# Hybrid attention layer on eight cores: a key copy made by VectorE, six places for cached values, later input splits and gates' rows ahead of a store

## Chip, cores and metric

One Trainium2 chip, one program on all 8 of its cores. A time is the device time of the slowest core in microseconds (us), less is better. All eight cores run the same instructions on different data.

## What is computed

One inference step of a decoder layer with two parallel head groups, for a prompt of 2048 positions and 8 sampled sequences of 8 new positions each, which look back on a paged cache of 8192 positions:

```python
p  = x @ w_in                      # columns: q | k | v | gate logits | pooling channels
qc = cumsum(log_sigmoid(f + b_f))  # over positions; for the sampled rows the cached sums go ahead
s  = q @ k.T * 64**-0.5 + qc[:, None] - kc[None, :]      # 8 heads of 64, causal
att = softmax(s) @ v
mix = concat([att, pool(u) @ w_pool * pool_scale]) @ w_out
x1 = layer_norm(2**0.25 * x + mix)
x2 = layer_norm(2**0.25 * x1 + conv_ffn(x1))
```

Outputs are x2 for prompt and samples, the new keys, values and gates, and the last rows that pooling and convolution need. Everything is float32; the kernel splits each operand of a product into a high part, rounded to fp32r, and the rest, and makes three passes (high by high, high by rest, rest by high).

## The kernel before

Core c owns 256 positions of the prompt (258 columns with two more ahead of them) and one sampled sequence. It needs keys and values of all earlier positions and works them out itself, from a window of 2048 positions in eight groups of 256. Three stages follow one another, each with its own function: `stage_project` (names with A_ in the trace), `stage_attention` (B_) and `stage_ffn` (C_). Every engine has its own list of instructions, written out by hand; semaphores tie the lists together.

**Projection.** The work is a list of 60 items, `ITEMS` (line 171): item (gi, j) is, for j < 4, half of the values of a tile of group gi, for j >= 4 a block of its keys. Each is three passes of TensorE over eight slices of the input. The last twelve items stand in another order, ending with (7, 7). All engines run through this list, and the work on the sampled sequence is spread over it: in items 0 to 24 the cached keys (batches, `key_batches`, line 176), then the softmax over 8192 cached positions, from item 31 on the cached values (32 of them, each 128 rows by 1024, `value_taus`, line 183).

- *Cached values.* GpSimd gathers value u (lines 1144 to 1174) into one of the four places of `cache`, which it also used for the cached keys: `load % RING`. It waits until the product of the value four earlier is done (`pv_done`). ScalarE rounds the place to `cv_hi`, a ring of three (`values_high`, line 718); VectorE writes the rest over the raw values (`values_rest`, line 970); TensorE multiplies with both (`times_v`, line 533, products on lines 541 and 542).
- *Inputs.* SyncE loads the input of group gi + 2 when group gi is done (`load_x`). ScalarE rounds it in two halves (`x_round`, line 621) and VectorE takes the rests (`x_rest`), for group gi + 1 in the items of group gi that `X_AT` names (line 174): j = 3 and 5, and in group 6 j = 3 and 4. Within an item both engines first split the item's own result, then probabilities, then values (ScalarE: input before values; VectorE: input last, line 1127).
- *Gates.* At the end the gate sums are stored to HBM as rows `sc_aug` by four stores (line 430, `aug_stored`). The attention stage reads them as extra rows of keys and queries, so that a product adds them to the logits. Keys go to HBM by `store_k` (line 400), once for every two blocks; the last store is that of item (7, 7), at line 403.

**Attention.** Logits of a head are keys by queries, in 8 steps of two key tiles of 128; 8 heads make 64 steps. In step t TensorE makes a first set of logits (kind 1, for the maximum) and, 15 steps later (`LAG`), the same logits again with the maximum put in as rows (kind 2, for the exponentials); 19 steps later come the products with values. The logits go through three banks of PSUM. `ka` holds the high part of a head's keys twice, in its two halves of 64 partitions, `kb` the rest and the gate rows; there are three key buffers (`KB`), head h in buffer h mod 3. SyncE loads them by halves of 1024 keys (`load_k`, line 1259) as soon as the second logits of the head three earlier are done: for heads 0 to 2 the high part once, and GpSimd copies it into the other half of the partitions (`twin`, line 1620); for heads 3 to 7 the high part is loaded twice (line 1266). Each load counts 16 on `k_in`, on which TensorE waits (line 1340). The first head's keys are loaded ahead (`load_first_keys`, line 1241). In every step VectorE takes the maximum (`maximum`, line 1506), at the end of a head the top of it (line 1525), and between the steps it takes out and normalises the heads that are done (`take_out`, `normalise`). GpSimd takes the rests of the exponentials (line 1611).

Between the stages SyncE's list is: the gate stores, the last key store, the second half of the first head's keys (two loads), a wait for the gate stores, then three small loads of gate rows:

```python
load_first_keys(1)
sp.wait_ge(keep["stores"]["aug_stored"], stores["aug_stored"])
load_rows(0, 0)
sp.dma_start(qb[HD:AUG, :, :].bitcast(F32), sc["aug"][:, 0:4, SEQ - QC:]...)
load_rows(0, 1)
sp.wait_ge(keep["last_done"], keep["last_n"])
```

**The rest** (`stage_ffn`): output projection, layer norms and the convolutional feed-forward part.

## Time and profile before

| what | value |
|---|---|
| time, median of 3 runs | 763.24 us (762.84 to 765.26) |
| time of the profiled execution | 758.21 us |
| its span on the slowest core (core 2) | 756.1 us |
| spans of cores 0 to 7 | 746.9, 754.6, 756.1, 745.0, 754.5, 749.6, 754.3, 745.7 us |
| mean granted TensorE clock of cores 0 to 7 | 0.971, 0.969, 0.966, 0.977, 0.975, 0.976, 0.971, 0.975 |

The span is the time from the first to the last instruction of a core, as the hardware profiler saw it in one execution; the time is what the device needed for the whole program. The granted clock is a share of TensorE's full speed. In the rows further down an operation is named by its engine (PE is TensorE's product, DVE VectorE, ACT ScalarE, POOL GpSimd, SPq the DMA queue of SyncE), its line, and what it writes and reads; a bracket tells how long the engine had been idle before it and what ended that.

### The profile page before, as it was taken

What the parts mean: (1) busy time and instruction counts of PE and PEld (TensorE: products, weight loads), DVE (VectorE), ACT (ScalarE), POOL (GpSimd) and SP (SyncE); (2) the same over time, 40 slices, a digit from 0 to 9 for tenths busy, and PEclk for the clock granted to TensorE, in tenths of its full rate; (3) what the DMA queues carried; (4) which work ended last, traced back from release to release, by engine and by line L of the source; (5) the groups of instructions that cost most, each with busy time, mean ns of one, the idle gap of its engine ahead of it and who ended that gap; (6) DMA issues with size and microseconds to landing.
All of it is one profiled execution on the core that took longest, in us unless ns stands there. A gap on an engine that the chain in (4) does not pass through costs nothing. (4 is left out here: it accounts for less than half of the span.)

```text
span 756.1 us, 14168 instructions; the slowest of 8 cores (745.0 to 756.1 us)
## 1 busy us (share of the span) xinstructions
PE 690.6 (91%) x5341; PEld 666.7 (88%) x5341; DVE 491.3 (65%) x864; ACT 378.6 (50%) x728; POOL 291.6 (39%) x408
## 2 busy tenths in 40 slices
PE   3999999999998997998979999969599999999992
PEld 3989999999987996988879999868499999999991
DVE  3656757577657764654736665658879999856515
ACT  4346535443445354412435556745378878755312
POOL 0127222221022332201446666605759776540033
PEclk9999999999999999999989999979799999999997
DMA  8989796775467877828778877052355655336401
GB/s 238 262 212 215 222 266 194 225 210 169 150 181 257 284 216 246 234 74 208 246 213 223 242 188 251 29 178 57 142 164 198 194 171 180 129 123 230 151 2 58
DMA packets 74871, 140.50 MB, mean 186 GB/s; under 512 B 8940, under 2 KB 50444, under 8 KB 74804
## 3 DMA queue, kind: packets, MB, share of 16 engines
q1 hardware_dynamic: 65508, 105.78, 46.4%
q0 software_dynamic: 9296, 33.82, 15.3%
q8 instruction: 43, 0.70, 0.4%
q14 instruction: 24, 0.20, 0.1%
HBM read 115.60 MB, written 23.96 MB: 185 GB/s over the span
## 5 line engine op out<-in xcount | busy, mean ns | idle before, releaser
L146 PE MATMUL C_ps_all<-C_x_hi,C_u_hi 128*128 128x266 f32 x352 | 101.4, 288 | 8.9 <-POOL C_x_lo L2136 8.9
L148 PE MATMUL C_ps_all<-C_x_hi,C_u_lo 128*128 128x266 f32 x352 | 101.2, 288 | 0.0
L147 PE MATMUL C_ps_all<-C_x_lo,C_u_hi 128*128 128x266 f32 x352 | 101.0, 287 | 0.0
L1357 PE MATMUL B_ps_l<-B_qa,B_ka 128*128 128x258 f32 (+2 forms) x256 | 72.2, 305 | 8.9 <-DMA B_kb<-sc_aug 4.9
L1173 POOL DMA_INDIRECT A_cache<-cache_v,A_idx x32 | 34.3, 1072 | 116.4 <-PE A_ps_o L542 103.9
L146 PE MATMUL A_ps_a<-A_x_hi,A_wk_hi 128*128 128x256 f32 (+1 forms) x256 | 76.0, 297 | 1.0 <-DVE A_kst L858 1.0
L146 PEld LDWEIGHTS C_ps_all<-C_x_hi,C_u_hi 128*128 128x128 f32 x352 | 67.2, 191 | 9.3 <-issue 9.3
L148 PE MATMUL A_ps_a<-A_x_hi,A_wk_lo 128*128 128x256 f32 (+1 forms) x256 | 74.1, 290 | 0.0
L147 PE MATMUL A_ps_a<-A_x_lo,A_wk_hi 128*128 128x256 f32 (+1 forms) x256 | 74.1, 289 | 0.0
L1611 POOL TENSOR_TENSOR B_p_lo<-B_p,B_p_hi 128x516 fp32r<-128x516 f32 x45 | 58.3, 1297 | 40.2 <-ACT B_p_hi L1462 40.1
L146 PE MATMUL A_ps_b<-A_wv_hi,A_x_hi 128*128 128x264 f32 (+1 forms) x240 | 69.8, 291 | 2.4 <-DVE A_wv_lo L825 1.8
L1173 POOL DMA_INDIRECT A_cache<-cache_k,A_idx x32 | 32.0, 999 | 100.0 <-PE A_ps_t L491 68.6
L1358 PE MATMUL B_ps_l<-B_qb,B_kb 68*128 68x258 f32 (+5 forms) x256 | 68.1, 288 | 0.0
L147 PE MATMUL A_ps_b<-A_wv_lo,A_x_hi 128*128 128x264 f32 (+1 forms) x240 | 67.9, 283 | 0.0
L148 PE MATMUL A_ps_b<-A_wv_hi,A_x_lo 128*128 128x264 f32 (+1 forms) x240 | 67.8, 283 | 0.0
L147 PEld LDWEIGHTS C_ps_all<-C_x_lo,C_u_hi 128*128 128x128 f32 x352 | 67.3, 191 | 0.0
L148 PEld LDWEIGHTS C_ps_all<-C_x_hi,C_u_lo 128*128 128x128 f32 x352 | 67.1, 191 | 0.0
L2006 DVE TENSOR_TENSOR C_u_lo<-C_u_raw,C_u_hi 128x1024 fp32r<-128x1024 f32 x44 | 59.4, 1349 | 10.7 <-ACT C_u_hi L1867 10.7
L1357 PEld LDWEIGHTS B_ps_l<-B_qa,B_ka 128*128 128x128 f32 x256 | 50.3, 197 | 10.7 <-DMA B_kb<-sc_aug 5.5
L941 DVE TENSOR_TENSOR A_kt_lo<-A_ps_t,A_kt_hi 128x512 fp32r<-128x512 f32 x64 | 41.2, 685 | 26.5 <-ACT A_kt_hi L702 26.4
L1450 ACT ACTIVATE B_p<-B_ps_l 128x516 f32<-128x516 f32 x56 | 33.7, 603 | 41.1 <-PE B_ps_l L1358 36.6
L973 DVE TENSOR_TENSOR A_cv_lo<-A_cache,A_cv_hi 128x1024 fp32r<-128x1024 f32 x32 | 38.9, 1223 | 21.5 <-ACT A_cv_hi L726 20.7
(301 smaller groups left out, 2292.2 us busy)
## 6 DMA issues: line engine op xcount, KB each, us to landing
C_u_raw<-w_up_t SPq DMA_DIRECT2D x44, 512.0 KB, 4.4
C_wd_raw<-w_down_t SPq DMA_DIRECT2D x16, 704.0 KB, 4.2
sc_v<-A_vst SPq DMA_DIRECT2D x12, 768.0 KB
sc_k<-A_kst SPq DMA_DIRECT2D x16, 512.0 KB, 4.2
A_x_raw<-x_prev SPq DMA_DIRECT2D x7, 1024.0 KB
B_ka<-sc_k SPq DMA_DIRECT2D x26, 256.0 KB
B_va<-sc_v SPq DMA_DIRECT2D x8, 768.0 KB, 6.7
B_vl<-sc_v SPq DMA_DIRECT2D x8, 768.0 KB, 9.5
```

Source lines behind the costliest of these rows:

```text
L146: nc.tensor.matmul(out, a_hi, b_hi, start=first, stop=False)
L147: nc.tensor.matmul(out, a_hi, b_lo, start=False, stop=False)
L148: return nc.tensor.matmul(out, a_lo, b_hi, start=False, stop=last)
L941: nc.vector.tensor_tensor(kt_lo[:, tau % 2, :], ps_t[:, tau % 2, :], kt_hi[:, tau % 2, :].bitcast(F32), ALU.subtract)\
L973: nc.vector.tensor_tensor(cv_lo[:, b, :], cache[:, b, :], cv_hi[u % VR][:, :].bitcast(F32), ALU.subtract)\
L1173: pool.indirect_dma_start(cache[:, load % RING, :], None, src, bass.IndirectOffsetOnAxis(ap=idx[:, u:u + 1], axis=0))\
L1357: nc.tensor.matmul(out, ka[b][:, keys], qa[:, h, cols], start=True, stop=False, skip_group_check=True)
L1358: last = nc.tensor.matmul(out, kb[b][rows, keys], qb[rows, h, cols], start=False, stop=not masked, skip_group_check=True)
L1450: last = nc.scalar.activation(p_all[:, i % RA, :, :], ps_l[:, n % BANKS, :, 0:QC], ACT.Exp, scale=SCALE)
L1611: last = nc.gpsimd.tensor_tensor(p_lo[:, i % RP, :, :], p_all[:, i % RA, :, :], p_hi[:, i % RP, :, :].bitcast(F32), ALU.subtract)
L2006: nc.vector.tensor_tensor(u_lo[:, n % UR, :, :], u_raw[:, n % UR, :, :], u_hi[:, n % UR, :, :].bitcast(F32), ALU.subtract)\
```

## The change

Four parts, in the three functions `stage_project`, `stage_attention` and their helpers.

- *Key copy.* `load_k` no longer loads the high part a second time for heads 3 to 7. VectorE copies it from the lower to the upper 64 partitions, 64 by 1024, in two halves per head (`twin`, new): the first in the step before the head begins, the second in the head's fourth step, each ahead of that step's maximum and after a wait for the half's loads. TensorE waits for the copy (`later_twins`), and the counts on `k_in` become smaller (`keys_in`).
- *Six places.* Cached values go to six places, in the order 4, 0, 1, 2, 3, 5. Place 4 lies over `ut`, a pooling buffer, place 5 over what the gates' series and the key turns used; the small buffers of the gates move to other addresses that are free by then. GpSimd's waits follow: the first value waits for the stores of the core's own keys and values and for pooling, the sixth for all key batches, the others for the key products that free their place or for the product six values earlier.
- *Inputs.* `X_AT` becomes j = 4 and 6, and in group 6 j = 4 and 5; in item (6, 5) ScalarE and VectorE do the input half ahead of the item's own split.
- *Gates' rows.* SyncE issues the second half of the first head's keys, the wait for the gate stores and the three loads of gate rows at the start of the last item, ahead of the last `store_k`.

```diff
-    X_AT = ((3, 5), (3, 4))
+    V_PLACE = (4, 0, 1, 2, 3, 5)
+    V_RING = len(V_PLACE)
+    X_AT = ((4, 6), (4, 5))
+    X_EARLY = (GROUPS - 2, 5)
+    def value_place(u):
+        return V_PLACE[u % V_RING]
+    def value_in(u):
+        return 16 * ((TAUS // 2 // RING if value_place(u) < RING else 0) + u // V_RING + 1)
...
+        raw = [cache[:, r, :] for r in range(RING)] + [m.alias(f"cv_raw{i}", [P, 2 * AW], F32, a)[:, :] for i, a in enumerate((ut_at, slot5_at))]
+        low = [cv_lo[:, r, :] for r in range(RING)] + [m.alias(f"cv_low{i}", [P, 2 * AW], F32R, a)[:, :] for i, a in enumerate((ut_at, slot5_at))]
...
             for k, (gi, j) in enumerate(ITEMS):
+                if k == len(ITEMS) - 1:
+                    keep["load_first_keys"](1)
+                    keep["load_gates"]()
                 if j in (1, 3):
                     store_v(2 * gi + j // 2)
                 if j in (5, 7):
                     store_k(gi, (j - 4) // 2)
...
-                last = nc.tensor.matmul(ps_o[:, :], probs, cv_lo[:, load % RING, values], start=False, stop=False, skip_group_check=True)
+                last = nc.tensor.matmul(ps_o[:, :], probs, low[place][:, values], start=False, stop=False, skip_group_check=True)
...
-                act.wait_ge(cache_in[load % RING], 16 * (load // RING + 1))
+                act.wait_ge(cache_in[value_place(u)], value_in(u))
...
+                if (gi, j) == X_EARLY:
+                    x_round(gi + 1, 1)
                 if j < 4:
                     v_high(2 * gi + j // 2, j % 2)
...
-                nc.vector.tensor_tensor(cv_lo[:, b, :], cache[:, b, :], cv_hi[u % VR][:, :].bitcast(F32), ALU.subtract)\
+                nc.vector.tensor_tensor(low[place], raw[place], cv_hi[u % VR][:, :].bitcast(F32), ALU.subtract)\
                     .then_inc(s["cv_lo_done"], 1)
...
-                    if old < TAUS // 2:
-                        pool.wait_ge(s["t_done"], 2 * old + 2)
+                if load < TAUS // 2:
+                    src, u, place = io["cache_k"], load, load % RING
+                    if load >= RING:
+                        pool.wait_ge(s["t_done"], 2 * (load - RING) + 2)
+                else:
+                    src, u = io["cache_v"], load - TAUS // 2
+                    place = value_place(u)
+                    if u >= V_RING:
+                        pool.wait_ge(s["pv_done"], 2 * (u - V_RING) + 2)
+                    elif place < RING:
+                        pool.wait_ge(s["t_done"], 2 * (TAUS // 2 - RING + place) + 2)
+                    elif u == 0:
+                        pool.wait_ge(s["own_stored"], 48)
+                        pool.wait_ge(s["pooled_done"], G)
                     else:
-                        pool.wait_ge(s["pv_done"], 2 * (old - TAUS // 2) + 2)
...
+                        pool.wait_ge(s["qk_done"], BATCHES)
+                pool.indirect_dma_start(raw[place], None, src, bass.IndirectOffsetOnAxis(ap=idx[:, u:u + 1], axis=0))\
+                    .then_inc(cache_in[place], 16)
...
+    def keys_in(h):
+        return 48 * (h // KB + 1) - (0 if h % KB else 16)
...
+        def load_gates():
+            nc.sync.wait_ge(keep["stores"]["aug_stored"], dict(keep["stage_a_stores"])["aug_stored"])
+            load_rows(0, 0)
+            nc.sync.dma_start(qb[HD:AUG, :, :].bitcast(F32), sc["aug"][:, 0:4, SEQ - QC:].rearrange("h k t -> k h t")).then_inc(s["q_aug"], 16)
+            load_rows(0, 1)
...
                 sp.dma_start(ka[b][0:HD, keys].bitcast(F32), hi).then_inc(k_in[b][half], 16)
-                if h >= KB:
-                    sp.dma_start(ka[b][HD:P, keys].bitcast(F32), hi).then_inc(k_in[b][half], 16)
                 sp.dma_start(kb[b][0:HD, keys].bitcast(F32), lo).then_inc(k_in[b][half], 16)
...
-            load_first_keys(1)
-            sp.wait_ge(keep["stores"]["aug_stored"], stores["aug_stored"])
-            load_rows(0, 0)
-            sp.dma_start(qb[HD:AUG, :, :].bitcast(F32), sc["aug"][:, 0:4, SEQ - QC:].rearrange("h k t -> k h t")).then_inc(s["q_aug"], 16)
-            load_rows(0, 1)
             sp.wait_ge(keep["last_done"], keep["last_n"])
...
-                    pe.wait_ge(k_in[b][half], (48 if b else 32) + 64 * (h // KB))
+                    pe.wait_ge(k_in[b][half], keys_in(h))
                     if h < KB:
                         pe.wait_ge(s["twin_done"], 2 * h + half + 1)
+                    else:
+                        pe.wait_ge(s["later_twins"], 2 * (h - KB) + half + 1)
...
+            def twin(h, half):
+                keys = slice(half * HALF, (half + 1) * HALF)
+                dve.wait_ge(k_in[h % KB][half], keys_in(h))
+                nc.vector.tensor_copy(ka[h % KB][HD:P, keys], ka[h % KB][0:HD, keys]).then_inc(s["later_twins"], 1)
...
                     take_out((t - PV_LAG) // PAIRS - 1)
+                for half in range(2):
+                    ahead = t + 1 - half * PAIRS // 2
+                    if ahead % PAIRS == 0 and KB <= ahead // PAIRS < H:
+                        twin(ahead // PAIRS, half)
                 if t < STEPS:
                     maximum(t)
```

## Rows read from the trace of the kernel before

**Rows 1.** Page, part 1: busy us, share of the span, instructions of each engine.

```profile
PE 690.6 (91%) x5341; PEld 666.7 (88%) x5341; DVE 491.3 (65%) x864; ACT 378.6 (50%) x728; POOL 291.6 (39%) x408
```

**Rows 2.** TensorE's waits by line and releaser: us in total, times, longest.

```profile
PE A_ps_o L541 <- DVE A_cv_lo L973: 7.1, 5, 3.2
...
PE B_ps_l L1357 <- DMA B_kb<-sc_aug: 4.9, 3, 3.6
```

**Rows 3.** Timeline, change of stages: start us, us, engine, line, operation, [idle before <- releaser].

```profile
335.53 2.49 SPq L430 DMA_DIRECT2D sc_aug<-A_ch  x4
...
341.84 0.36 SPq L403 DMA_DIRECT2D sc_k<-A_kst  x1
...
343.80 0.48 SPq L1274 DMA_DIRECT2D B_kb<-sc_aug  x1
...
345.44 0.43 ACT L1481 CAST B_vt<-B_ps_m 128x128 fp32r<-128x128 f32 x2 [1.10 <-DMA sc_k<-A_kst]
...
349.93 0.36 PE L1357 MATMUL B_ps_l<-B_qa,B_ka 128*128 128x258 f32 x1 [3.32 <-issue]
...
352.49 1.04 POOL L1626 CAST B_ka<-B_ka 64x1024 fp32r<-64x1024 f32 x1 [3.61 <-DMA B_kb<-sc_aug]
...
358.93 0.28 PE L1357 MATMUL B_ps_l<-B_qa,B_ka 128*128 128x258 f32 x1
```

**Rows 4.** Windows: its us, busy PE, PEld, DVE, ACT, POOL, clock, DMA share, GB/s.

```profile
230.88:234.29 3.41, 3.41 (x17) 3.31 (x16) 3.41 (x3) 1.15 (x2) 0.00 (x0) 0.50 1.02 342
...
377.00:384.00 7.00, 5.45 (x45) 4.93 (x43) 2.66 (x5) 3.26 (x8) 4.21 (x4) 1.00 0.99 246
```

**Rows 5.** Timeline, first values; the last row is core 0's.

```profile
212.24 1.01 POOL L1173 DMA_INDIRECT A_cache<-cache_v,A_idx  x1 [30.22 <-PE A_ps_o L542]
...
228.07 1.04 ACT L726 CAST A_cv_hi<-A_cache 128x1024 fp32r<-128x1024 f32 x1 [3.92 <-DMA A_cache<-cache_v,A_idx]
...
230.43 0.50 PE L541 MATMUL A_ps_o<-A_cv_hi,A_pr 128*128 128x512 f32 x1 [2.42 <-DVE A_cv_lo L973]
...
231.02 0.50 PE L541 MATMUL A_ps_o<-A_cv_hi,A_pr 128*128 128x512 f32 x1 [0.46 <-DVE A_cv_lo L973]
```

**Rows 6.** Timeline, the last group's input and a late gather.

```profile
294.81 1.04 ACT L634 CAST A_x_hi<-A_x_raw 128x1024 fp32r<-128x1024 f32 x1 [4.82 <-DMA A_x_raw<-x_prev]
...
296.83 1.23 DVE L973 TENSOR_TENSOR A_cv_lo<-A_cache,A_cv_hi 128x1024 fp32r<-128x1024 f32 x1 [5.59 <-ACT A_cv_hi L726]
...
303.99 0.29 PE L146 MATMUL A_ps_b<-A_wv_hi,A_x_hi 128*128 128x264 f32 x1
...
322.65 1.27 DVE L973 TENSOR_TENSOR A_cv_lo<-A_cache,A_cv_hi 128x1024 fp32r<-128x1024 f32 x1 [1.08 <-ACT A_cv_hi L726]
```

**Rows 7.** Timeline, starts of groups 4 and 5 and the splits before them.

```profile
212.49 0.39 PE L146 MATMUL A_ps_b<-A_wv_hi,A_x_hi 128*128 128x256 f32 x1 [0.52 <-DVE A_x_lo L809]
...
212.68 1.28 DVE L1004 TENSOR_TENSOR A_st<-A_st,A_mb 128x512 f32<-128x512 f32 x2
...
244.40 2.00 ACT L726 CAST A_cv_hi<-A_cache 128x1024 fp32r<-128x1024 f32 x2
...
249.07 0.28 PE L146 MATMUL A_ps_b<-A_wv_hi,A_x_hi 128*128 128x256 f32 x1
```

**Rows 8.** Durations, attention: ns least/median/most; then busy us, mean ns of one.

```profile
L1574 DVE CAST B_qa<-K_q_lo x1: 693/693/693, 341.8 to 341.8; 64x1032 fp32r<-64x1032 f32 x1
...
L1525 DVE TENSOR_TENSOR B_top<-B_acc x8: 427/686/1207, 359.6 to 466.8; 128x258 f32<-128x258 f32 x8
...
L1611 POOL TENSOR_TENSOR B_p_lo<-B_p,B_p_hi 128x516 fp32r<-128x516 f32 x45 | 58.3, 1297 | 40.2 <-ACT B_p_hi L1462 40.1
...
L1515 DVE TENSOR_TENSOR B_acc<-B_acc,B_ps_l 128x516 f32<-128x516 f32 x48 | 33.1, 689 | 25.5 <-PE B_ps_l L1358 22.6 <-PE B_ps_l L1361 1.5
```

**Rows 9.** Timeline, TensorE: late first half of head 3, late second of 6.

```profile
386.83 0.58 PE L1357 MATMUL B_ps_l<-B_qa,B_ka 128*128 128x258 f32 x1 [3.63 <-DMA B_kb<-sc_aug]
...
444.36 0.39 PE L1357 MATMUL B_ps_l<-B_qa,B_ka 128*128 128x258 f32 x1 [0.89 <-DMA B_kb<-sc_aug]
```

More of the change, by code:

```diff
@@ L315, in stage_project @@
         own_in = [m.sem(f"own_in{i}") for i in range(XQ)]
-        cache_in = [m.sem(f"cache_in{r}") for r in range(RING)]
+        cache_in = [m.sem(f"cache_in{r}") for r in range(V_RING)]
         FIRST_K = MAXW
@@ L533, in times_v @@
             def times_v(tau):
-                load, ch = TAUS // 2 + tau // 2, tau // CHUNK
+                place, ch = value_place(tau // 2), tau // CHUNK
                 pe.wait_ge(s["cv_lo_done"], tau // 2 + 1)
@@ L776, in scalar @@
                     w_round(2 + k)
[L777 removed]
+                if j in X_AT[gi == GROUPS - 2] and gi + 1 < GROUPS and (gi, j) != X_EARLY:
                     x_round(gi + 1, X_AT[gi == GROUPS - 2].index(j))
@@ L1244, in tail_bank, with load_rows @@
             return (ps_o if i % 2 else ps_m)[:, 0:256].rearrange("p (b a d) -> p b a d", b=2, a=2)[:, :, a, :]
+        def load_rows(h, half):
+            b, keys = h % KB, slice(half * HALF, (half + 1) * HALF)
+            nc.sync.dma_start(kb[b][HD:BOTH, keys].bitcast(F32), sc["aug"][h, 4:10, keys]).then_inc(k_in[b][half] if h else s["q_aug"], 16)
+        def load_gates():
[3 more added lines that the diff above has]
+            load_rows(0, 1)
         def load_first_keys(half):
@@ L1269, in load_k @@
                     load_rows(h, half)
-            def load_rows(h, half):
-                b, keys = h % KB, slice(half * HALF, (half + 1) * HALF)
-                sp.dma_start(kb[b][HD:BOTH, keys].bitcast(F32), sc["aug"][h, 4:10, keys]).then_inc(k_in[b][half] if h else s["q_aug"], 16)
             def load_v(pair, half):
```

29 lines of the change are left out of this document (13 added, 16 removed).

## Prediction

> **What bounds the kernel now.** The page's first part comes first: TensorE is busy for 690.6 of 756.1 us and no other engine for more than two thirds of that [rows 1]. So the change can gain only where TensorE stands still, or runs at the lower of its two clock levels (1.2 for 2.4 GHz) after it stood still. TensorE's list of waits names two lines that the change touches: 7.1 us in five waits for the rest of a cached value, and 4.9 us in three waits for keys [rows 2]; a third, of 3.32 us, stands at the first product of the attention stage [rows 3]. The windows give the clock's part: a stretch of 3.41 us at 0.50 follows the 2.42 us wait of the value phase [rows 4, 5], and there are three more of its kind behind long waits, from 299.14 and 350.34 us (3.41 each) and from 384.48 us (6.82). A stretch at 0.50 does half of its work, so I price it at half its length: 1.7 us for 3.41.
>
> From the end of the attention stage on, no instruction of the program changes, so I leave that last third as it is.
>
> **Six places for values.** Value u is gathered into place u mod 4 once product u-4 is done; now six may lie ahead. Before the first product frees a place, GpSimd stands idle for 30.22 us [rows 5]; the fifth and sixth gather fall into that idle time, and every later one starts two products sooner. The sixth is the one for which ScalarE waited 3.92 us, and TensorE after it 2.42 [rows 5]. That goes, with its 1.7 at half clock. Next in line is VectorE's own order there: on core 0, where no gather was late, the wait one item on is 0.46 us [rows 5], and I leave it in. Gain: 2.42 + 1.7 - 0.46 = 3.66. Near the end VectorE waits 1.08 us for a late gather ahead of the gates' series [rows 6], with TensorE behind it: gain 1.05. The two extra waits of GpSimd (own stores, pooling) ended long before; I cost them at nothing, at most one gather of 2 us if they had not. Bytes are the same.
>
> **Inputs split an item later.** Two sides. In favour: at 289.99 us ScalarE stood 4.82 us for the last group's input, with the splits of values queued behind it; VectorE got its value at 296.83, TensorE began item (7, 1) at 303.99 [rows 6]. Afterwards a whole item of value splits goes ahead of that wait. If the input lands at 294.81 as before, ScalarE does input half, value, input half; VectorE's value rest still starts at 296.83 and takes 1.23, two input rests of the same shape follow, and (7, 1) starts at 300.5: gain 3.5, which holds the stretch at half clock from 299.14.
>
> Against: the rest of an input half stands last in VectorE's list of an item, so an item later it comes behind other work. Group 4's second half now comes behind the two subtractions of the top that end at 212.68 + 1.28 = 213.96; TensorE, which started on it at 212.49 after 0.52 of waiting [rows 7], would start at 214.0: cost 1.5. Group 5's second half falls on item (4, 6), which already splits probabilities and two values. ScalarE's pair of value splits ended at 246.40 [rows 7]; some 1.0 later with the input half ahead of it, then a value rest and the input rest (1.23 each) on VectorE: 249.9, where item (5, 0) began at 249.07 [rows 7]. Cost 0.85. Group 6's has no such pile, cost 0. Bounds: 0 if VectorE runs ahead there, 4 in all if the first wait also drops the clock; I take the sums.
>
> Value phase together: -3.66 - 1.05 - 3.5 + 1.5 + 0.85 = -5.9.
>
> **Gates' rows ahead of a store.** SyncE issues the four gate stores from 335.53 to 338.02, then waited for the last key block's second store (341.84), two key loads, and only at 343.80 the first gate rows; TensorE resumed 6.1 us later, at 349.93, after 3.32 idle [rows 3], with 1.7 of half clock behind it. Now the key half and the three small loads go before that store. They start when the gate stores have landed, which the trace does not show. The nearest store, eight times as large, took 3.6 us (341.84 to ScalarE's start at 345.44); the longest small transfer took 6.1 [rows 3]. From 338.02 that is 340 to 343.5, the rows are there at 346 to 349.6, and TensorE is ready at 346.6. I take the store's value and less, being the same kind: gone, gain 3.32 + 1.7 = 5.0; the other end leaves about 3 us of idle time. What the move delays is that store, by up to 1.5 us, with the split of the tail tiles (345.44) behind it; TensorE wants it half a microsecond after its first product, so up to 1 us. Next late are head 1's keys: their copy on GpSimd runs 352.49 to 353.5, and head 1 would start at 358.93 - 5.0 = 353.9 [rows 3]. That holds by 0.4 us.
>
> **The second key copy.** Ten loads of 256 KB go. Where the queues are full, as from 377 us (0.99 busy, 246 GB/s [rows 4]), each is 1.07 us. In their place stand ten copies on VectorE: the same shape took 693 ns [rows 8]. Here GpSimd works beside them. A VectorE instruction with two operands in SBUF took 427 ns alone and up to 1207 beside GpSimd, 686 in the median [rows 8]; so I add 0.3 (bounds 0 and 0.8): 1.0 us each. The copy stands between landing and product, so for head 3, whose keys were 3.63 us late [rows 9], 1.07 less and 1.0 more is no gain. The other two waits (4.9 - 3.6 = 1.3) are second halves, behind two removed loads: 2.1 earlier, 1.0 later, gone. The copy also waits on VectorE with that step's maximum, the top and the normalising queued behind. A step is about 2 us (28 from 386.83 to 444.36 [rows 9]). A bank is wanted again a step and 0.5 us after it was begun: room 2.4. Second half: taking out the head about 0.4 (half of the maximum's columns, an estimate), copy 1.0, maximum 0.69 [rows 8]: 2.1, it fits; with 0.8 of waiting 2.6, 0.2 over. I put 0.5 on all ten. Gain 1.3 - 0.5 = 0.8.
>
> The Trainium skill, SBUF — State Buffer, section Who interferes with whom, says that VectorE's two-port copies and GpSimd lock each other out for a whole instruction. The spread of 427 to 1207 ns agrees; by that rule in full the sum would be the lock's of the rivals.
>
> **Sum.** -5.9 - 5.0 - 0.8 = -11.7 on the slowest core. The profiled execution took 758.21 (span 756.1 and 2.1 around it): 746.5. The median of the runs is 5.0 above that execution; I take the difference over: 763.24 - 11.7 = **751.5 us**. The other cores near the top have the same three kinds of wait, so none should take over by much.
>
> **Rivals.**
> 1. *The later splits eat the value phase.* Each of the three moves meets a full VectorE, and the last input lands later still, since gathers now run beside it: of the 5.9 nothing stays. 757.4. For it: VectorE's two late rests above; against: 4.82 us of plain waiting goes. Chance 0.14.
> 2. *The gate rows are no earlier,* as the gate stores land at 343.5, or the delayed store takes over the wait: 0.5 stays of the 5.0. 756.0. Chance 0.08.
> 3. *Full gain*: the rests run in VectorE's gaps, the costs of 1.5, 0.85 and 0.5 are not met and head 3's lateness shrinks by 1: 747.6. Chance 0.12.
> 4. *The lock.* Each copy waits out one of GpSimd's splits, 1.30 us [rows 8], and takes 2.0. Second halves then need 0.4 + 2.0 + 0.69 = 3.1 of 2.4, first halves 0.2 + 2.0 + 0.69 = 2.9: 1.2 a head, 6 for five, and head 3 and the other two waits lose 2: 763.24 - 10.9 + 7 = 759.3. Chance 0.07. The rule of the Trainium skill named above is its ground.
> 5. *Slower: VectorE waits for landings.* All five heads' keys land as late as head 3's; the maximum behind the copy holds the banks, TensorE stops 2 us a head and then runs at half clock (1.7): 18.5. 763.24 - 10.9 + 18.5 = 770.8. It decides from 2.7 us a head on (13.4 over five). Only head 3's first half is late by that much now, so 0.09.
>
> That the change does nothing can't be: the loads and the order in the queue are other instructions.
>
> **Numbers.** The forecast, 751.5 with 748 to 755 of its own, has the remaining 0.50. Its bounds (costs of splits to 4, gate rows to 3 of 5, copies 0 to 0.8 dearer) and rivals 1 to 4 span 746 to 760; left out are rival 5 and the ends of 3 and 4. Below 0.3% (2.3 us) a run can't be told from no change. Forecast, rivals 1 to 3 and half of 4 are faster by more, less a few hundredths of their upper ends: 0.84; these and the rest of 4 are no change: 0.07; rival 5 slower: 0.09.
>
> **What would show it.** Right: the value line's waits fall from 7.1 to under 2 us; a wait of some 2 us for an input rest at item (4, 0), and a new one under 1 at (5, 0); no idle time above 1 us before the first attention product, and no half clock after it; the ten copies at 0.7 to 1.5 us; head 3 still late by about 3.6. Wrong: copies near 2 us with waits on the maximum behind them; waits for inputs above 2 us in several places; the attention stage's first product still held by the gate rows.

## Result and the profile after

The changed kernel takes 758.63 us in the median of 12 runs (754.83 to 761.11), the kernel before 766.06 in runs made beside them: ratio 0.9913, 95% interval 0.9888 to 0.9937. That is 0.87% or 6.7 us faster; the forecast was 11.7. Of the 7.1 us between 758.63 and the forecast of 751.5, 2.8 are the kernel before itself, whose median was 763.24 in the three runs that the forecast had and 766.06 here; the rest was not gained. The profiled execution took 756.74, with a span of 754.7 on core 5, where before's took 758.21: the execution that the forecast was read from had been a short one.

In three of the five rounds of runs below one die ran at a lower clock in every execution, and there only the cores of the other die are compared. So the times of experiments are given as the mean over such cores and executions, less the same mean of the kernel before on the same chip, with a 95% interval from resampling the executions. The changed kernel stands at -3.8 us (-4.7 to -2.8) in this measure (run e9 below). The slowest core gained more, 6.0 in the same runs, since it stood 8.0 us above the mean of the eight before and 5.6 after.

The page's first part, to be held against [rows 1]:

```profile
PE 690.9 (92%) x5341; PEld 665.9 (88%) x5341; DVE 497.1 (66%) x874; ACT 378.6 (50%) x728; POOL 295.4 (39%) x408
```

TensorE does the same work; ten VectorE instructions are new. TensorE's waits, to be held against [rows 2]:

```profile
PE A_ps_b L146 <- DVE A_x_lo L829: 4.0, 3, 2.1
PE B_ps_l L1394 <- DMA B_qb<-B_mrow: 3.6, 1, 3.6
PE B_ps_l L1394 <- issue: 3.1, 5, 0.8
PE A_ps_o L560 <- DVE A_cv_low L993: 2.1, 2, 1.6
```

The value line fell from 7.1 to 2.1 us, and no wait is put down to keys on this core; of the five of "issue" four stand behind late copies. In their place stand input rests (L829) and the rows of a maximum (`B_mrow`), which before cost 0.5 and 0.8 us. Stage by stage, from the starts of the items' and the attention's first products in the timelines, in us and as the mean of eight cores (two profiles of the changed kernel):

| stretch | before | changed | forecast for the slowest core |
|---|---|---|---|
| items 31 to 47: first values, inputs of groups 4 and 5 | 72.1 | 73.6 | -1.3 |
| items 48 to 58: last values, last input | 54.0 | 54.2 | -4.6 |
| last item to the first attention product | 12.8 | 9.2 | -5.0 with the next row |
| attention | 147.2 | 148.2 | -0.8 |

Together the four stretches come to 0.9 us less, where the times say 3.8: before's one profile is of a short execution, with a mean core of 750.8 us, and over the executions of the rounds below that mean is 752.5 to 755.9. Runs e1 to e4 below leave some stretches as they were, and there, on four cores each, the first is 72.9 and 73.3 us, the second 53.9 and 54.1, the third 12.6 to 13.6, attention 148.0 and 148.3. Against these the changed kernel is some 3 us shorter: 3.9 gained in the third, half a us lost in the first.

The gates' rows did what was forecast at their own place; the value phase and attention gained nothing. Where its first part went, in the timeline of VectorE and TensorE around item (4, 0):

```profile
212.57 1.28 DVE L1024 TENSOR_TENSOR A_st<-A_st,A_mb 128x512 f32<-128x512 f32 x2
213.77 1.22 DVE L829 TENSOR_TENSOR A_x_lo<-A_x_raw,A_x_hi 128x1024 fp32r<-128x1024 f32 x1
...
215.04 0.38 PE L146 MATMUL A_ps_b<-A_wv_hi,A_x_hi 128*128 128x256 f32 x1 [2.05 <-DVE A_x_lo L829]
```

The input rest stands behind the two subtractions of the top, where before TensorE waited 0.52 us [rows 7]. The windows (columns as in [rows 4]) show what follows that wait and two later ones:

```profile
215.72:219.13 3.41, 3.41 (x18) 3.41 (x17) 0.80 (x2) 1.24 (x2) 0.00 (x0) 0.50 0.93 290
301.05:307.88 6.83, 5.46 (x25) 5.46 (x26) 2.78 (x4) 0.00 (x0) 0.00 (x0) 0.50 0.47 164
...
365.90:372.73 6.83, 4.68 (x22) 4.60 (x23) 1.60 (x5) 1.82 (x3) 0.30 (x1) 0.50 0.45 141
```

The wait of 2.06 us is on all 16 cores of two profiles, the half clock behind it on 12. Where both come, items (3, 7) and (4, 0) take 11.7 us together; where the clock stays, 10.25; before 8.7. The last group's input, in the timeline, to be held against [rows 6]:

```profile
296.84 1.05 ACT L653 CAST A_x_hi<-A_x_raw 128x1024 fp32r<-128x1024 f32 x1 [2.15 <-DMA A_x_raw<-x_prev]
297.80 1.04 ACT L744 CAST A_cv_hi<-A_cv_raw 128x1024 fp32r<-128x1024 f32 x1
...
298.87 1.23 DVE L993 TENSOR_TENSOR A_cv_low<-A_cv_raw,A_cv_hi 128x1024 fp32r<-128x1024 f32 x1 [3.73 <-ACT A_cv_hi L744]
...
300.15 0.50 PE L560 MATMUL A_ps_o<-A_cv_hi,A_pr 128*128 128x512 f32 x1 [1.63 <-DVE A_cv_low L993]
...
302.42 0.59 PE L146 MATMUL A_ps_b<-A_wv_hi,A_x_hi 128*128 128x264 f32 x1 [1.53 <-DVE A_x_lo L829]
```

ScalarE still stands at the input with the split of a value behind it; VectorE, TensorE and a half clock follow. From the issue of the load to ScalarE's first half it took 14.7 us in the mean of 16 cores, 12.2 before. The change of stages, against [rows 3]:

```profile
335.73 2.44 SPq L449 DMA_DIRECT2D sc_aug<-A_ch  x4
...
339.59 0.44 SPq L1284 DMA_DIRECT2D B_kb<-sc_aug  x1
...
340.81 0.38 SPq L419 DMA_DIRECT2D sc_k<-A_kst  x1
...
345.87 0.36 PE L1394 MATMUL B_ps_l<-B_qa,B_ka 128*128 128x258 f32 x1 [0.55 <-issue]
346.38 0.45 SPq L1311 DMA_DIRECT2D B_ka<-sc_k  x1
...
349.87 0.93 SPq L1330 DMA_DIRECT2D sc_v<-B_vt  x2
...
361.12 1.58 SPq L1349 DMA_DIRECT2D B_qb<-B_mrow  x2
...
368.05 0.58 PE L1394 MATMUL B_ps_l<-B_qa,B_ka 128*128 128x258 f32 x1 [3.60 <-DMA B_qb<-B_mrow]
```

The gates' rows go out at 339.59 and the first product waits 0.55 us. But the key loads of heads 1 and 2 still follow the landing of the last key store. They begin half a microsecond behind that product; in the kernel before they began 4.5 us ahead of it:

```profile
345.43 0.45 SPq L1264 DMA_DIRECT2D B_ka<-sc_k  x1
```

The rows of head 0's maximum, issued at 361.12, stand behind them, and the product that needs them starts 6.9 us later, after 3.60 of waiting. Over the cores two waits grew: for these rows from 0.16 us to 2.0 (the mean of two profiles), and at the transposes of the top from 0.55 to 1.8. The copies, in the timeline of GpSimd and VectorE:

```profile
407.03 1.29 POOL L1657 TENSOR_TENSOR B_p_lo<-B_p,B_p_hi 128x516 fp32r<-128x516 f32 x1 [1.25 <-ACT B_p_hi L1499]
407.42 1.45 DVE L1567 CAST B_ka<-B_ka 64x1024 fp32r<-64x1024 f32 x1 [0.51 <-DMA B_kb<-sc_aug]
...
414.95 0.69 DVE L1567 CAST B_ka<-B_ka 64x1024 fp32r<-64x1024 f32 x1
```

A copy takes 0.69 us when GpSimd is not at work as it begins. That was so for all 46 of the 80 copies of this profile for which VectorE did not have to wait; of the 34 whose keys VectorE waited for, 23 took longer, like the one of 1.45 here.

### The profile page after: what moved, and what is told of

Same layout as the page of the kernel before. It is cut to its first block and busy times, and to the rows that moved or that the text cites. A ratio compares the mean times of both kernels' runs of the same rounds, so it can differ in the third digit from the quotient of the medians.

```text
span 754.7 us, 14167 instructions; the slowest of 8 cores (743.5 to 754.7 us)
## 1 busy us (share of the span) xinstructions
PE 690.9 (92%) x5341; PEld 665.9 (88%) x5341; DVE 497.1 (66%) x874; ACT 378.6 (50%) x728; POOL 295.4 (39%) x408
## 5 line engine op out<-in xcount | busy, mean ns | idle before, releaser
L146 PE MATMUL A_ps_b<-A_wv_hi,A_x_hi 128*128 128x264 f32 (+1 forms) x240 | 71.9, 300 | 5.9 <-DVE A_x_lo L829 4.0
L146 PE MATMUL A_ps_a<-A_x_hi,A_wk_hi 128*128 128x256 f32 (+1 forms) x256 | 73.9, 289 | 0.6 <-DVE A_kst L878 0.6
L1657 POOL TENSOR_TENSOR B_p_lo<-B_p,B_p_hi 128x516 fp32r<-128x516 f32 x45 | 60.0, 1336 | 36.9 <-ACT B_p_hi L1499 36.8
L148 PE MATMUL A_ps_a<-A_x_hi,A_wk_lo 128*128 128x256 f32 (+1 forms) x256 | 72.1, 282 | 0.0
L147 PE MATMUL A_ps_a<-A_x_lo,A_wk_hi 128*128 128x256 f32 (+1 forms) x256 | 72.0, 281 | 0.0
L1204 POOL DMA_INDIRECT A_cache<-cache_k,A_idx x32 | 30.3, 948 | 102.4 <-PE A_ps_t L510 69.7
L147 PE MATMUL A_ps_b<-A_wv_lo,A_x_hi 128*128 128x264 f32 (+1 forms) x240 | 69.7, 290 | 0.0
L148 PE MATMUL A_ps_b<-A_wv_hi,A_x_lo 128*128 128x264 f32 (+1 forms) x240 | 69.7, 290 | 0.0
L2052 DVE TENSOR_TENSOR C_u_lo<-C_u_raw,C_u_hi 128x1024 fp32r<-128x1024 f32 x44 | 59.7, 1357 | 12.9 <-ACT C_u_hi L1913 12.9
L146 PEld LDWEIGHTS A_ps_b<-A_wv_hi,A_x_hi 128*128 128x128 f32 x240 | 47.1, 196 | 9.0 <-DVE A_x_lo L829 5.6
L721 ACT CAST A_kt_hi<-A_ps_t 128x512 fp32r<-128x512 f32 x64 | 34.5, 592 | 39.6 <-PE A_ps_s L523 38.9
## 6 DMA issues: line engine op xcount, KB each, us to landing
A_x_raw<-x_prev SPq DMA_DIRECT2D x7, 1024.0 KB, 12.5
```

What stands on the lines that cost most here:

```text
L146: nc.tensor.matmul(out, a_hi, b_hi, start=first, stop=False)
L147: nc.tensor.matmul(out, a_hi, b_lo, start=False, stop=False)
L148: return nc.tensor.matmul(out, a_lo, b_hi, start=False, stop=last)
L721: nc.scalar.copy(kt_hi[:, tau % 2, :], ps_t[:, tau % 2, :]).then_inc(s["kt_hi_done"], 1)
L1204: pool.indirect_dma_start(raw[place], None, src, bass.IndirectOffsetOnAxis(ap=idx[:, u:u + 1], axis=0))\
L1657: last = nc.gpsimd.tensor_tensor(p_lo[:, i % RP, :, :], p_all[:, i % RA, :, :], p_hi[:, i % RP, :, :].bitcast(F32), ALU.subtract)
```

## Experiments

Times against the kernel before (mean core, 95% interval), and the four stretches of the table above, in us. A stretch is from one profile and four or eight cores; between e11 and g1, and between f1 and g2, which are the same kernels, it differs by up to 1.9. The rounds were e1 to e4; e5, e6, e8 and e9; e7 and e10 to e12; f1 to f4; g1 and g2: each has its own executions of the kernel before.

| run | against before | 31-47 | 48-58 | to attention | attention |
|---|---|---|---|---|---|
| e1, gates' rows only | -1.4 (-3.2, 0.5) | 72.9 | 53.9 | 9.2 | 149.8 |
| e2, key copies only | -3.3 (-5.1, -1.4) | 73.3 | 54.1 | 12.6 | 145.5 |
| e3, six places only | -2.0 (-3.7, -0.2) | 70.5 | 55.8 | 13.1 | 148.0 |
| e4, later inputs only | -0.1 (-2.2, 1.9) | 73.7 | 53.9 | 13.6 | 148.3 |
| e9, the whole change | -3.8 (-4.7, -2.8) | 73.4 | 54.8 | 9.3 | 147.9 |
| e5, late split in the last group only | -6.1 (-7.3, -4.7) | 70.8 | 53.7 | 9.0 | 149.3 |
| e6, first values after the rows | 2.4 (1.3, 3.5) | 73.4 | 53.1 | 8.9 | 155.8 |
| e8, e5 and e6 | 0.6 (-0.4, 1.6) | 70.7 | 53.6 | 9.0 | 155.2 |
| e7, lead of four | 1.5 (-1.2, 4.0) | 74.9 | 57.3 | 9.2 | 149.0 |
| e10, heads 1 and 2 ahead | 0.5 (-1.9, 2.9) | 74.0 | 52.9 | 9.4 | 151.0 |
| e11, e5 and values ahead of the last input | -8.5 (-10.7, -6.2) | 70.6 | 50.0 | 8.6 | 147.2 |
| e12, e10 and e11 | -6.4 (-8.8, -3.9) | 70.6 | 51.0 | 9.1 | 151.0 |
| f1, e11 and head 1 ahead | -10.7 (-12.8, -8.5) | 71.5 | 49.9 | 9.0 | 147.3 |
| f2, e11 without the gates' rows | -7.0 (-9.6, -4.1) | 71.5 | 48.7 | 12.9 | 147.9 |
| f3, e11 and input in halves | -9.6 (-11.8, -7.3) | 70.6 | 50.2 | 8.6 | 148.4 |
| f4, f1 and f3 | -10.9 (-12.9, -8.7) | 70.6 | 51.2 | 9.4 | 146.1 |
| g1, e11 again | -7.8 (-9.0, -6.5) | 70.7 | 51.5 | 9.0 | 148.9 |
| g2, f1 again | -10.7 (-11.9, -9.5) | 70.7 | 50.6 | 9.5 | 145.4 |

**One part alone.** Each takes one of the four parts of the diff as it stands in the change, and leaves the rest of the kernel as before.

> The kernel before with the gates' rows alone moved ahead of the last key store. Theory (the queue gives it back): the idle time before the first attention product falls from 3.3 to under 0.6 us on every core, but the key loads of heads 1 and 2 and the first values still start behind the last store, so the rows of head 0's maximum, which stand behind them in the queue, land later against the products: a new wait of 2 to 4 us on them, with half clock after it, while head 3's wait for keys (3.6) shrinks. From the last projection item to the end of attention 2 to 3 us less, the run 1 to 3 us faster. Rival (the move is worth its whole price): no new wait, the same stretch 4.5 to 5.5 us shorter, the run 4 to 6 us faster.

The wait before attention went (9.2 us; 12.6 to 13.6 in e2 to e4, which do not move the rows), and attention was longer, by 2.6 us than in before's profile and by 1.5 to 1.8 than in e3 and e4, which leave it as it was: waits of 3.2 and 4.0 us for the rows of the maximum on two of four cores, 0.7 to 2.7 at the transposes. That is the theory's mechanism; the run's -1.4 has zero in its interval.

> The kernel before with the second key copy of heads 3 to 7 made by VectorE, and nothing else. Theory: a copy takes 0.69 us where its keys are there, and 1.1 to 1.8 where it has to wait for them; TensorE stands 0.47 or 0.78 us at each late one, 3 to 5 of the ten on a core; head 3's first wait stays at 2 to 4 us, as its loads start no sooner. Attention stage within 1.5 us of before. Rival (ten loads fewer make the keys early): the waits for keys, 4.1 us in the mean over the cores, fall under 1.5 and the stage is 2 to 5 us shorter. Second rival (the lock): most of the ten copies take 1.5 to 2 us, also those that wait for nothing, and the stage is 3 us or more longer.

Waits for keys were 0, 0, 2.9 and 0.8 us on four cores, with two to four waits of 0.46 to 0.79 for late copies. The stage was 1.7 us shorter than in before's profile, 2.5 to 2.8 than in e3 and e4. So the first rival holds and the theory fell: from issue to landing a half of heads 4 to 7 took 6.7 us in the mean, 8.1 before, by its semaphore's events.

> The kernel before with six places for cached values, and nothing else. Theory: the first late value (waits of 0.3 to 3.5 us before, by core, and half clock behind the longer ones) is gone on all cores, 0.5 stays; but the last group's input, which took 9.7 to 14.3 us from issue to landing before (12.2 in the mean), takes about 2 us more beside gathers that run further ahead, and the products of items (6, 5) and (7, 1) wait for it, 3 to 5 us with half clock behind. From the first value product to the last item 0 to 3 us shorter, and the cores closer together. Rival (the six places keep their whole gain): the input lands as before, the stretch is 4 to 5 us shorter on the cores that were late.

The first late value is gone on all four cores, and items 31 to 47 take 70.5 or 70.6 us on each of them, as on the three cores of the kernel before that had no late value there; the mean of before's eight was 72.1, and 72.9 and 73.3 in e1 and e2 beside this run. The last values wait instead. ScalarE and TensorE on core 1:

```profile
294.04 1.04 ACT L649 CAST A_x_hi<-A_x_raw 128x1024 fp32r<-128x1024 f32 x1 [9.18 <-DMA A_x_raw<-x_prev]
...
297.14 1.04 ACT L740 CAST A_cv_hi<-A_cv_raw 128x1024 fp32r<-128x1024 f32 x1
297.34 0.79 PE L556 MATMUL A_ps_o<-A_cv_hi,A_pr 128*128 128x512 f32 x1 [8.28 <-DVE A_cv_low L987]
```

A value's split stands behind the input, for which ScalarE was idle 9.18 us. On the four cores TensorE's wait was 3.0 to 8.3 us, more than the theory had put down, and items 48 to 58 lost 1.8 of what the first values gained.

> The kernel before with the inputs split an item later (and in item (6, 5) ahead of the item's own split), and nothing else. Theory: the wait for the input rest at item (4, 0) grows from 0.52 to 2.06 us on every core and TensorE runs at half clock behind it (3.41 us, 1.7 lost): 3 us in all; item (5, 0) starts 0.9 later; the wait at the last group's input falls by 1 to 3 us if it lands as before. Net from +1 to +3 us, the run slower by that or the same. Rival (the later split pays, as the forecast had it): the last group's item starts 3.5 us sooner, the cost is 2.4 at most, net -1 us or better.

Stretch 31 to 47 is 1.6 us longer than in before's profile, but only 0.4 and 0.8 longer than in e2 and e1: the four cores had no late first value either, with four places, as the delay at item (4, 0) gave the gathers time; cost and gain nearly cancel. So parts two and three of the change remove the same stall, one of them at a price. Stretch 48 to 58 is 53.9, as without any change there (53.9 and 54.1): the later split of the last input gained nothing even without the six places.

The four parts alone add up to 6.8 us, the whole change (e9) gives 3.8. With intervals of about 2 us each the difference is not clear of noise; a stall that two parts remove is counted twice in the sum.

**Which inputs should be split late.**

```diff
-    X_AT = ((4, 6), (4, 5))
+    X_AT = ((3, 5), (4, 5))
```

> The changed kernel, but the inputs of groups 1 to 6 are split where they were before (j = 3 and 5); only the last group's is split later (j = 4 and 5). Theory (the later split costs in the early groups and pays in the last alone): the wait of 2.06 us at item (4, 0) falls to about 0.5 and its half clock goes, item (5, 0) loses its 0.9; the first late value stays away, as the six places do that alone; the last group's input stays late. Projection 3 to 4 us shorter than in the changed kernel, the run as much faster. Rival (the early delay only moved a wait): without it the gathers come late again at the first values, or the last input's wait grows by as much: within 1 us of the changed kernel.

> The changed kernel itself, on the chip of the three runs above, so that they stand against it there. Expected 0.985 to 0.995 of the kernel before, and its waits as in the first profile: 2.06 us at item (4, 0), 2 to 4 us for the rows of head 0's maximum, under 0.6 at the first attention product. If one of these three is not there again, it belongs to one execution and not to the change.

e5 is 2.3 us (0.9 to 3.6) faster than e9, and it lies in items 31 to 47 (70.8), so the cost of the early groups is as the theory says. That the later split pays in the last group is not shown: stretch 48 to 58 is 53.7. Ratios to before 0.9898 (0.986 to 0.9937) and 0.992 (0.989 to 0.995). The waits of the changed kernel were there again in e9, with up to 0.78 us at the first attention product.

```diff
-                if j in X_AT[...] and gi + 1 < GROUPS and (gi, j) != X_EARLY:
+                if j in X_AT[...] and gi + 1 < GROUPS - 1:
                     x_round(gi + 1, X_AT[...].index(j))
...
                         values_high(u)
+                if (gi, j) == (GROUPS - 2, X_AT[1][0]):
+                    x_round(gi + 1, 0)
```

> The changed kernel with the inputs of groups 1 to 6 split at j = 3 and 5 again, and the last group's first half behind the value splits of item (6, 4) on ScalarE, not ahead of them. Theory (value products at item (6, 5) wait since ScalarE stands at the late input with their splits queued behind): the value wait of up to 5.4 us there goes on all cores, the wait for the input rest at item (7, 1) stays at 1 to 3 us, the projection is 4 to 6 us shorter than in the changed kernel, 2 us more than without the swap. Rival (the input itself is late and TensorE waits for it one item on instead): the value wait goes, the input's at (7, 1) grows by as much, and it is worth what the earlier splits alone were worth, 2 us.

With e5's edit in it too. The value wait is gone on all four cores, the wait for the input rest is 0.2 to 4.0; stretch 48 to 58 falls to 50.0 (51.5 in g1 below). The theory holds, and the rival in part: on a core with a late input TensorE waits one item on.

> The kernel of the late split behind the values again (inputs of groups 1 to 6 split as before the change, the last group's first half behind the value splits of item (6, 4)). Theory (the later split of the inputs costs in the early groups and pays in the last alone, and a late input must not stand ahead of splits that are ready): 0.985 to 0.989 of the kernel before, where the changed kernel had 0.991 to 0.992. Rival (only the mean core gains, not the slowest): 0.990 to 0.993.

0.9855 (0.9815 to 0.9896), in the theory's range: the slowest core gains too.

**What makes the input late.** A run upon the changed kernel:

```diff
+                    if u >= RING:
+                        pool.wait_ge(s["pv_done"], 2 * (u - RING) + 2)
                     if u >= V_RING:
                         pool.wait_ge(s["pv_done"], 2 * (u - V_RING) + 2)
```

> The changed kernel with its six places, but a gather waits for the product of the value four earlier, as before the change. Theory (gathers that run further ahead share the transfer of the last group's input): it takes 12 us again from issue to ScalarE's first half, in the mean over the cores, not 14. Rival (the input takes 14 us for another reason, say where it stands against the stores): 14 us as in the changed kernel. The first late value stays away in both cases, since the delay at item (4, 0) covers it.

14.7 us: the rival, so the lead of the gathers is not the cause. The traces show why: the lead hardly changes what stands beside the load. In the kernel before five gathers are issued around it, 4.5 and 0.6 us ahead and 0.7, 4.2 and 8.5 behind; in the changed kernel and in e7 the same five come 0.2 to 0.4 earlier, and a sixth at 11.9 to 12.5, which in the kernel before came at 14.1, on the one core whose load lasted so long. What fell is the rate: from the issue to ScalarE's first half the DMA engines were as busy, and moved less. Windows on core 2 before and core 5 of the changed kernel, columns as in [rows 4]:

```profile
281.66:294.81 13.15, 11.99 (x85) 10.54 (x83) 5.26 (x8) 3.47 (x10) 4.67 (x4) 1.00 0.94 294
...
283.12:296.84 13.72, 13.55 (x100) 12.57 (x99) 6.61 (x10) 4.74 (x11) 4.72 (x5) 1.00 0.95 258
```

In the mean of eight cores a core moved 301 GB/s before and 273.5 in each of two profiles of the changed kernel, with shares of 0.95 and 0.93 to 0.94. In e3, with the six places alone, the load took 14.5 us at 257 GB/s; in e1 and e2, which leave the projection up to its last item as it was, 11.7 and 12.9 us at 303 and 296. Why the rate falls is not shown. For f3, upon e11:

```diff
+                if gi == GROUPS - 1:
+                    for half, landed in enumerate((s[f"x_in{gi % 2}"], x_last)):
+                        part = slice(half * DC // 2, (half + 1) * DC // 2)
+                        sp.dma_start(x_raw[:, gi % 2, part, 0:OWN], io["x_prev"][gi - 1][:, part, :]).then_inc(landed, 16)
+                    return
```

> The kernel of the late split behind the values, with the last group's input loaded as two halves, each with a semaphore of its own. Theory (ScalarE waits for the whole transfer where it needs half): the first half is there 4 to 7 us sooner, ScalarE's wait of 1.6 us at it goes, the input rest at item (7, 1), for which TensorE waited 0.2 to 4.0 us, falls to under 1 us, the last items 1 to 2 us shorter. Rival (the second half comes as late as the whole did and is waited for in its place): no change over 0.7 us.

ScalarE no longer waited for the first half, which it took up 12.8 us after its issue on all four cores (14.5 in the mean of e11), and waited up to 3.7 for the second instead: TensorE's wait remained, 0.2 to 3.7 us. The rival.

**The queue behind the last key store.**

```diff
             load_k(2, 1)
-            load_v(0, 0)
             store_tail(2)
...
                 if h == 0:
+                    load_v(0, 0)
                     store_tail(3)
```

> The changed kernel, but the first half of the first values (1.5 MB) is issued after the rows of head 0's maximum, not before. Theory (the rows wait in a queue of some 4.9 MB, 19 us at 250 GB/s): the rows land within 3 us of their issue, not 6.9, the wait of 2.4 to 3.6 us before the second logits goes with its half clock; head 3's keys take some of it back, with waits of 1 to 3 us; attention 2 to 4 us shorter. Rival (the rows wait for something else, their own small descriptors or the stores of tail values): the wait of 2 us or more stays, and the stage is as long as in the changed kernel. Second rival: the values are late at their first product, with a wait of over 2 us there.

The wait for head 0's rows is zero on all eight cores: behind those 1.5 MB they had been late. But the run is 6.2 us slower than e9 (4.9 to 7.4). SyncE and TensorE on core 6:

```profile
363.37 1.58 SPq L1348 DMA_DIRECT2D B_qb<-B_mrow  x2
365.00 0.43 SPq L1323 DMA_DIRECT2D B_va<-sc_v  x1
...
376.86 0.70 SPq L1348 DMA_DIRECT2D B_qb<-B_mrow  x1
...
386.23 0.58 PE L1394 MATMUL B_ps_l<-B_qa,B_ka 128*128 128x258 f32 x1 [6.65 <-DMA B_qb<-B_mrow]
```

Head 1's rows, issued at 376.86, now stand behind the values, and the wait there is 5.1 us in the mean of eight cores (2.4 to 7.1), where head 0's had been 2.0. A backlog was moved, not removed; the expectation had looked at head 3's keys and at the values only.

> The two edits above together: only the last group's input split later, and the first values behind the rows of head 0's maximum. Theory: the two gains lie in different stages and add, 5 to 8 us faster than the changed kernel. Rival: the cores gain, but the slowest of the eight is set by a wait that neither touches (the last group's input), 2 us or less.

Attention as in e6; the projection as in e5. Neither theory nor rival: one edit lost more than the other gained.

```diff
             sp.wait_ge(keep["last_done"], keep["last_n"])
+            load_k(1, 0)
+            load_k(1, 1)
+            load_k(2, 0)
+            load_k(2, 1)
             for name in ("k_stored1", ...):
                 sp.wait_ge(keep["stores"][name], stores[name])
-            load_k(1, 0)
-            load_k(1, 1)
             store_tail(0)
             store_tail(1)
-            load_k(2, 0)
-            load_k(2, 1)
```

> The changed kernel, but the loads of the keys of heads 1 and 2 are issued as soon as the projection's last product is copied out, not after the landing of the last key store (they read what earlier stores wrote). Theory (the gates' rows move gained 3.3 us at the first product and lost it again, as the loads behind the last store stayed where they were): key loads of heads 1 and 2 start 3 to 5 us sooner against the first product, the rows of head 0's maximum, 4.9 MB of transfers behind them, land in time: the wait of 1.1 to 3.6 us falls under 1 us on most cores, attention 2 to 4 us shorter, the run 2 to 4 us faster than the changed kernel. Rival (the stretch is bound by bytes, not by the start): the queue is as full, the wait moves to head 1's rows or head 3's keys, as it did where the first values were put last, and the stage changes by less than 1 us.

The rows' wait went on all four cores, and attention became longer: 2.8 to 5.0 us at the transposes of the top. On core 6:

```profile
350.38 0.94 SPq L1330 DMA_DIRECT2D sc_v<-B_vt  x2
...
359.20 0.43 ACT L1518 CAST B_vt<-B_ps_m 128x128 fp32r<-128x128 f32 x2 [11.27 <-DMA sc_v<-B_vt]
...
361.20 0.69 PE L1413 MATMUL B_ps_m<-K_ident,B_top 128*128 128x128 f32 x2 [4.99 <-DVE B_top L1562]
```

The stores of the tail values went behind eight key transfers; ScalarE may not write the third tail tile before the first is stored (11.27 us of waiting), VectorE's list stands behind that split, and the transposes behind both.

> The two edits above together, in different stages. Theory: the gains add, 6 to 9 us faster than the changed kernel, near 0.980 to 0.984 of the kernel before. Rival: the shorter projection brings the key loads up against the last stores, and half of the gain is lost again at the rows of the maxima.

Attention is 151.0 us, as in e10 and 3.8 more than in e11, so the gains do not add. The loss is at the transposes of the top (2.8 to 4.6 us), as in e10, and not at the rows of head 0's maximum, where the rival had it: no core waited for them.

For f1, upon e11, head 1's keys alone:

```diff
             sp.wait_ge(keep["last_done"], keep["last_n"])
+            load_k(1, 0)
+            load_k(1, 1)
             for name in ("k_stored1", ...):
                 sp.wait_ge(keep["stores"][name], stores[name])
-            load_k(1, 0)
-            load_k(1, 1)
             store_tail(0)
             store_tail(1)
             load_k(2, 0)
```

> The kernel of the late split behind the values (inputs of groups 1 to 6 split as before, the last group's first half behind the value splits), with the keys of head 1 alone issued ahead of the wait for the last stores; the stores of the tail values stay ahead of head 2's keys. Theory (the rows of head 0's maximum wait for the loads behind the last store, and the transposes of the top for the stores of the tail): the wait for the rows falls under 1.5 us, the wait at the transposes stays at 1 to 3 us, attention 1 to 2 us shorter than without this edit. Rival (bytes bind, wherever they stand): one wait grows as the other falls, within 0.7 us.

> The two edits above together. Theory: the gains add, 2 to 4 us faster than the kernel of the late split behind the values. Rival: within 1 us of it.

> The same, with the keys of head 1 issued ahead of the wait for the last stores. Theory: another 1 to 2 us, 0.983 to 0.987 of the kernel before. Rival (bytes bind wherever they stand): equal to the other within 0.7 us.

The waits at the transposes are 0.16 to 0.31 us on all twelve cores of f1 and g2, 1.9 in e11; those for the rows 0.6 and 1.1, 1.6 in e11. Attention in g2 is 145.4, in g1, on the same chip, 148.9, and the mean core of g2 is 2.9 us (1.8 to 4.0) faster: the theory, and more than it asked for. f1 and f3 in their round differ by less, 1.1 (-0.6 to 2.6). f4 is f1 within its interval. On the slowest core of g2, SyncE and TensorE:

```profile
335.97 0.38 SPq L419 DMA_DIRECT2D sc_k<-A_kst  x1
336.39 0.51 SPq L1313 DMA_DIRECT2D B_ka<-sc_k  x1
...
341.67 0.35 PE L1396 MATMUL B_ps_l<-B_qa,B_ka 128*128 128x258 f32 x1 [1.20 <-issue]
...
344.51 0.94 SPq L1332 DMA_DIRECT2D sc_v<-B_vt  x2
```

Head 1's keys start 5.3 us ahead of the first product (4.5 before the change), and the stores of the tail leave 2.8 us behind it, not 4.0 as in the changed kernel. g2 is the best version: 749.48 us against 764.27, ratio 0.9826 (0.9788 to 0.9864).

> The kernel of the late split behind the values, but without the move of the gates' rows: key copies, six places, and the last input's later split alone. Theory (of the 3.6 us that the move gains at the first product, attention loses 2.6 again): from the last projection item to the end of attention 1 to 2 us longer than with the move, and the run as much slower. Rival (the loss in attention is another's, and the move is worth its 3.6 and more): 3.5 to 5 us slower than with it.

e11 itself was not run in this round; f3 stands for it, as the halves alone gained nothing. f2 is 2.6 us (0.6 to 5.3) slower than f3 and 3.7 (1.8 to 6.1) slower than f1. By these means the move of the gates' rows is worth about half of its 5.0 where the loads behind it stay, and most of it where head 1's go with it.

## Why the prediction was right in sign and too large

Two steps failed: the gain of the later inputs, of which nothing came, and what the move of the gates' rows leaves behind in the queue, which took about half of that gain back. The first values were a term of the right kind and too large, the copies one too small.

- **Six places**: the mechanism was right (0.5 us of waiting at the first value on all 16 cores, and the late gather at the end gone), the size was not. 3.66 was read from core 2, one of the late cores; over the cores it is 1.6 (e3 against before's profile) to 2.8 (against e1 and e2 beside it), and the later inputs alone remove the same stall (e4), so that two parts of the change were paid for one gain.
- **Inputs, the cost**: the step at item (4, 0) had the delay right (2.06 us of idle time for 0.52) and left out the clock, which stood only in the bound: 3.0 us where it drops, not 1.5. Item (5, 0) cost 0.9 for 0.85.
- **Inputs, the gain**: this step failed. "If the input lands at 294.81 as before" did not hold: the load took 14.7 us, not 12.2; and the later split left a value's split behind it on ScalarE. Nothing stayed of 3.5, and nothing came in e4 and e5 either. Items 48 to 58 of e11 and g1, on other chips than e5, are 2 to 4 us shorter than in e5, which differs from them in the order on ScalarE alone. Why the load is slower stays open: not for the lead of the gathers (e7); with its DMA engines as busy as before a core moved 273.5 GB/s, not 301. Counted each from its own core's first instruction, the eight cores issue it within 3.4 us of one another, where they were 7.0 us apart; the traces have no common clock, and that the cores disturb each other was not tried.
- **Gates' rows**: the idle time went as forecast (3.3 to 4.5 us before; under 0.6 in the first profile, 0.78 at most in e9). The step "Next late are head 1's keys" looked at the right loads and stopped too soon: they came in time, but the rows of head 0's maximum and the stores of the tail, further back in the queue, did not. Half of the 5.0 was kept (f2 against f3: 2.6). That these two wait for what is ahead of them in the queue is shown by e6, e10 and g2.
- **Key copy**: the sign was right, the size too small: -3.3 for -0.8. The copy takes 0.69 us, not 1.0, a load arrives 1.4 sooner, not 1.07, and head 3, which the sum left as late as it was, waits under 1 us on three of four cores (e2).
- **Rivals**: the first, that the value phase keeps nothing, is what the profiles show, and the second, that the delayed loads take over the wait, came in half. The third had head 3 right. The fourth, the lock, is real, at the late copies alone. So is the fifth's wait, at single copies: on core 3 of the first profile VectorE stood 2.67 us for a landing and TensorE 2.42 behind it; three such waits of 1.85 to 2.42 are on the 16 cores.

The Trainium skill, SBUF — State Buffer, section Who interferes with whom: whoever comes first holds the shared pair for the whole instruction. The trace agrees: of the 80 copies in the first profile 23 took 0.93 to 1.80 us, and each of these ended 0.55 us after the end of the GpSimd instruction that was running when it began (16 of 80 in e9, with the same 0.55). The other 57 took 0.69: two of them began in the last 0.14 us of a GpSimd instruction, the rest when GpSimd was between two.

## What to carry to other kernels

When a transfer or a wait is moved ahead, list what stays behind it in the same queue, down to the small transfers that a product needs much later, and measure each one's place from the product, not from the clock: what does not move along is late by as much as was gained. An engine that must wait for a landing should have no ready work behind it in its list. A stall read from the slowest core is not the gain of the program, if the other cores come next.

## What was not expected of the hardware

A VectorE copy that meets GpSimd costs what is left of GpSimd's instruction and 0.55 us more; one issued when GpSimd is between two costs 0.69. So the same ten copies cost TensorE nothing when their keys are in time, and mostly 0.46 to 0.79 us each when they are late. The other side pays too: in the first profile 52 of GpSimd's splits of 128 by 516 began during such a copy of 0.69, and each ended 1.16 to 1.18 us after the copy's end and took up to 1.78, where one by itself takes 1.30. Rows of a kilobyte, issued behind several megabytes on the same queue, took up to 6.9 us to the product that needs them; with 1.5 MB less ahead the product came 3.1 to 3.9 us after their issue and did not wait.
